# Two experts per layer cast to bf16 ahead instead of nine, in a two-layer mixer and mixture-of-experts trunk

### Which function is being tuned?

```python
for l in range(2):
    m = hybrid_mixer(x, w_in[l], ..., w_o[l])            # 4 head groups on x @ w_in, then @ w_o
    x = layer_norm(ALPHA * x + m, ln1_g[l], ln1_b[l])
    f = grouped_moe(x, router_w, router_b, exp_w_gate[l], exp_w_up[l], exp_w_down[l])
    x = layer_norm(ALPHA * x + f, ln2_g[l], ln2_b[l])

# mixer: z = x @ w_in (1024 -> 2048); spatial gating | conformer convolution of 31 taps |
#        pooling over 2, 4, 8, 16 | short gated convolution; RMS norm per group; @ w_o
# mixture: 16 experts in 4 groups, the best group of each token, top 2 inside it
for e in range(16):
    h = silu(xt @ w_gate[e]) * (xt @ w_up[e])            # 1024 -> 512
    y = y + dense_gates[:, e:e+1] * (h @ w_down[e])      # 512 -> 1024
```

### What was edited?

`PRE` is now experts 0 and 1 of each layer; the other 14 are cast on the way into SBUF in the expert stage. Up to four copies may be in flight instead of two, and they are issued early in each mixer. At the start, the folding of the pooling weights into the projection (was `pe_start`) goes in two pieces inside the mixer's order, the diagonal tap matrices of the convolution are built in four parts, ahead of the loads of the remaining projection weights, the output projection of layer 0 is loaded ahead of x, and that of layer 1 is scaled and stored in four pieces instead of two, with most of x loaded before. For layer 1 the four parts of the taps go between the experts 3 to 6. The orders of steps of all engines and the PSUM banks are set anew; the steps themselves are as before.

```diff
-PRE = [e for e in range(NE) if e % 2 == 0 or e == 1]
+PRE = [(0, 1), (0, 1)]
-NHALF = 2 * len(PRE)
+NHALF = [2 * len(p) for p in PRE]
@@ cast
-        if k >= 2:
-            pool.wait_ge(s["dcast%d" % (k % 2)], 16 * (k // 2))
+        if k >= 4:
+            pool.wait_ge(s["dcast%d" % (k % 4)], 16 * (k // 4))
@@ pool_mixer, layer 0 (cast(first + 0) .. cast(first + 7) between the steps of blocks 0 and 1; layer 1: four)
-            vpw(0, 0); rpw(0, 0); csum(0); vpw(0, 1); cadd(0); vpw(0, 2); rpw(0, 1); rpw(0, 2); feed(0, 0); sadd(0); cpw(0, 0)
...
+            csum(0); vpw(0, 0); cadd(0); vpw(0, 1); rpw(0, 0); vpw(0, 2); cast(first + 0); sadd(0); rpw(0, 1); cpw(0, 0); cpw(0, 1)
...
@@ pool_expert
-            direct = e + 2 < NE and e + 2 not in PRE
+            direct = e + 2 < NE and e + 2 not in PRE[l]
...
+            if 3 <= e < 7 and l + 1 < L:
+                pool_taps(l + 1, e - 3)
@@ pool_start
-        xload(0)
-        for q in (1, 0, 3):
+        xload(0)
+        pool.dma_start(out=wbuf[:, WCUT[1]:WCUT[2]], in_=wm_d[0, :, WCUT[1]:WCUT[2]]).then_inc(s["dw1"], 16)
...
+        for part in range(4):
+            pool_taps(0, part)
+        for q in (0, 3):
             pool.dma_start(out=wbuf[:, WCUT[q]:WCUT[q + 1]], in_=wm_d[0, :, WCUT[q]:WCUT[q + 1]]).then_inc(s["dw%d" % q], 16)
         xload(1)
@@ sp_start
         sp.wait_ge(s["dw1"], 16)
-        for i in tiles_in(0):
-            sp_x(i)
-        sp.wait_ge(s["dw3"], 16)
-        sp_fold(0)
-        for i in tiles_in(1):
-            sp_x(i)
+        sp_fold(0, range(8), 9)
+        for b in range(2):
+            for i in tiles_in(b):
+                sp_x(i)
...
-        sp_fold(1)
-        for i in (7, 8):
+        for i in range(7, 15):
             sp_x(i)
-        for h in range(2):
-            sp.wait_ge(s["a_fo"], 12 + 4 * h)
-            sp.dma_start(out=wm1_d[:, 16384 + h * 4096:20480 + h * 4096], in_=view(lnp, 2048, 4096, BF16)).then_inc(s["dwf"], 16)
-        for i in range(9, NT):
+        for r in range(4):
+            sp_fold(1, (2 * r, 2 * r + 1), 15)
+            sp.wait_ge(s["a_fo"], 10 + 2 * r)
+            if r:
+                sp.wait_ge(s["dwf"], 16 * r)
+            o = 16384 + r * 2048
+            sp.dma_start(out=wm1_d[:, o:o + 2048], in_=view(lnp, 2048 + r % 2 * 1024, 2048, BF16)).then_inc(s["dwf"], 16)
+        for i in (15, 16):
             sp_x(i)
@@ pe_mixer, layer 0
-            zp(0, 0); uv(0, 0); zc(0, 0); zc(0, 1); gate(0, 0); conv(0, 0); conv(0, 1); turnY(0, 0); uv(0, 1); zs(0, 0); cm(0)
+            wturn(0); zc(0, 0); zc(0, 1); wmul(0); wturn(1); conv(0, 0); wmul(1); conv(0, 1); zs(0, 0); zs(0, 1); uv(0, 0); cm(0)
```

More of the change, by code:

```diff
@@ L62 @@
[L62 to L83, removed]
+U_BANK = [[(4, 5, 4, 0), (1, 4, 3, 0), (0, 3, 4, 1), (4, 1, 4, 5), (5, 3, 0, 0)],
+          [(0, 1, 3, 0), (1, 2, 3, 1), (4, 2, 4, 2), (0, 2, 4, 3), (0, 3, 0, 0)]]
+Z_BANK = [[(0, 1, 2, 0), (5, 2, 3, 0), (1, 1, 2, 5), (2, 0, 3, 4), (4, 1, 0, 0)],
+          [(0, 2, 3, 0), (2, 3, 3, 3), (0, 5, 0, 3), (0, 2, 5, 2), (5, 0, 0, 0)]]
@@ new lines @@
+G_BANK = [[(1, 0, 3, 0), (0, 5, 4, 5), (3, 0, 5, 2), (0, 2, 2, 4), (0, 1, 0, 0)],
+          [(0, 5, 4, 0), (4, 0, 5, 3), (3, 1, 3, 5), (1, 0, 5, 1), (4, 1, 0, 0)]]
+P_BANK = [[(1, 5, 0, 0), (1, 2, 4, 3), (4, 1, 2, 5), (3, 3, 0, 5), (1, 2, 0, 0)],
+          [(0, 0, 3, 0), (4, 0, 5, 2), (5, 1, 4, 3), (2, 0, 4, 5), (4, 2, 0, 0)]]
+O_BANK = [[((5, 3), (0, 2), (3, 2), (0, 0)), ((5, 1), (4, 2), (2, 4), (5, 2)), ((3, 0), (0, 3), (5, 2), (3, 4)), ((1, 3), (1, 3), (2, 5), (4, 0)), ((2, 5), (0, 4), (0, 0), (0, 0))],
+          [((0, 0), (4, 3), (5, 1), (0, 0)), ((1, 0), (0, 1), (1, 5), (0, 2)), ((0, 4), (3, 1), (5, 0), (1, 3)), ((5, 0), (4, 3), (4, 1), (1, 4)), ((5, 3), (4, 1), (0, 0), (0, 0))]]
@@ new lines @@
+A_BANK = [[(0, 2), (3, 3), (2, 5), (0, 3), (0, 2)],
+          [(4, 0), (0, 3), (3, 2), (4, 2), (0, 4)]]
+T_BANK = [[(1, 3), (2, 5), (1, 3), (3, 5), (3, 1)],
+          [(5, 2), (5, 4), (5, 0), (1, 3), (1, 2)]]
+V_BANK = [[(3, 5), (2, 5), (2, 5), (2, 5), (0, 0)],
+          [(4, 2), (5, 5), (3, 0), (1, 4), (3, 3)]]
+C_BANK = [[(3, 1), (0, 2), (4, 2), (0, 4), (2, 1)],
+          [(0, 3), (0, 4), (1, 5), (4, 1), (5, 0)]]
+H_BANK = [[(0, 2), (2, 3), (0, 5), (3, 2), (4, 3)],
+          [(1, 1), (5, 0), (5, 4), (3, 3), (3, 1)]]
@@ L86, in tiles_in @@
+B_BANK = [[(3, 3), (0, 1), (4, 0), (0, 3), (0, 2)],
+          [(5, 0), (1, 2), (1, 1), (5, 0), (2, 5)]]
+M_BANK = [[3, 5, 1, 5, 2],
+          [2, 1, 3, 5, 3]]
+W_BANK = [[0, 2, 1, 1, 0],
+          [5, 2, 5, 1, 1]]
+S_BANK = [[2, 1, 3, 1, 4],
+          [4, 2, 0, 5, 0]]
+W_PART = [(4, 5, 1, 0), (2, 0, 1, 4)]
 def tiles_in(b):
@@ L114, in came @@
 def came(l, e):
[L116 to L120, removed]
+    pre = e in PRE[l]
+    m = sum((f in PRE[k]) == pre and f % 2 == e % 2 and (k, f) < (l, e) for k in range(l + 1) for f in range(NE))
+    return ("dg%d" if pre else "dgp%d") % (e % 2), ("dd%d" if pre else "ddp%d") % (e % 2), m
 def aseq(l, i):
@@ L361, in group @@
             ins.then_inc(sem, 1)
[L363 to L379, removed]
     def pe_mixer(l):
@@ L402, in have_x, with wturn, wmul @@
                 pe.wait_ge(s["dt%d" % (block_of(i) % 2)], 16 * (block_of(i) // 2 + 1))
+        def wturn(m):
+            pe.wait_ge(s["dident"], 48)
+            pe.wait_ge(s["dparp"], 96)
+            for j in range(2):
+                take("X%d" % j, "a_wt", 2 * m + j + 1)
+                for kc in range(8):
+                    ins = pe.transpose(out=pT[j][:, kc * 128:(kc + 1) * 128], in_=wcb(m, kc, j), identity=identb[:, :])
+                ins.then_inc(s["p_wt"], 1)
+        def wmul(m):
+            pe.wait_ge(s["a_wt"], 2 * m + 2)
+            for q in range(4):
+                bank = W_PART[m][q]
+                take(bank, "v_wp", 4 * m + q + 1)
+                for kc in (2 * q, 2 * q + 1):
+                    for j in range(2):
+                        o = (kc % 2) * 256 + j * 128
+                        ins = pe.matmul(B[bank][:, o:o + 128], wct(j, kc * 128, (kc + 1) * 128), pbd(m, j), start=True, stop=True)
+                ins.then_inc(s["p_wt"], 1)
         def turnE(c, k):
@@ new lines, in pe_mixer @@
+            turnA(0, 1); conv(1, 1); gate(1, 0); zs(1, 1); turnA(0, 2); cm(1); zb(1, 1); route(0); zp(1, 1); zp(1, 2); zp(1, 3)
+            gate(1, 1); cv(1); uv(1, 2); rank(0); uv(1, 3); turnY(1, 0); turnY(1, 1); gate(1, 2); zc(2, 0); zc(2, 1); pwm(1, 0)
+            pwm(1, 1); turnY(1, 2); pwm(1, 2); pwm(1, 3); gate(1, 3); turnC(1, 0); sm_(1); uv(2, 0); conv(2, 0); turnC(1, 1)
+            out(1, 0); out(1, 1); turnC(1, 2); zp(2, 0); conv(2, 1); turnC(1, 3); out(1, 2); turnA(1, 0); turnY(1, 3); cm(2)
@@ new lines, in pe_mixer @@
+            gate(2, 0); turnA(1, 1); out(1, 3); zs(2, 0); cv(2); turnA(1, 2); turnY(2, 0); zs(2, 1); uv(2, 1); zb(2, 0); zb(2, 1)
+            turnA(1, 3); zp(2, 1); zp(2, 2); zp(2, 3); route(1); pwm(2, 0); gate(2, 1); pwm(2, 1); pwm(2, 2); pwm(2, 3); rank(1)
+            sm_(2); turnC(2, 0); uv(2, 2); uv(2, 3); turnC(2, 1); out(2, 0); turnY(2, 1); zp(3, 0); turnC(2, 2); out(2, 1)
+            turnC(2, 3); gate(2, 2); zc(3, 0); gate(2, 3); uv(3, 0); turnA(2, 0); zc(3, 1); turnY(2, 2); uv(3, 1); gate(3, 0)
@@ L730, in ac_pow, with fold, act_mixer, wcopy @@
         ac(out, out, AF.Exp, scale=-0.5, sem=sem)
-    def act_start():
-        act.wait_ge(s["v_init"], 2)
-        act.wait_ge(s["dconst"], 96)
-        for l in range(L):
+    def fold(l, r):
+        act.wait_ge(s["dwo"], 128 if l == 0 else 160 + 32 * r)
+        if l == 0 and r == 0:
+            act.wait_ge(s["dconst"], 96)
+        if l and r == 0:
+            act.wait_ge(s["v_wp"], 8)
+        if l and r >= 2:
+            act.wait_ge(s["dwf"], 16 * (r - 1))
+        for kc in (2 * r, 2 * r + 1):
+            ac(wo(kc, 0, 1024) if l == 0 else wfo(kc % 4), xtile(9 + kc if l == 0 else 15 + kc % 2), AF.Identity, scale=mg(l, kc), sem=s["a_fo"])
+    def act_mixer(l):
+        def wcopy(m):
             for j in range(2):
-                act.wait_ge(s["p_wt"], 6 * l + j + 1)
+                act.wait_ge(s["p_wt"], 6 * m + j + 1)
                 ac_copy(wct(j, 0, 1024), pT[j][:, :], s["a_wt"])
[L740 to L748, removed]
         def castE(c, k):
@@ new lines, in act_mixer @@
+            castA(4, 1); copyA(4, 0); copyA(4, 1); rtanh(4)
+        else:
+            castE(0, 0); castE(0, 1); copyE(0, 0); copyE(0, 1); castE(0, 2); zcast(0, 0); copyE(0, 2); zcast(0, 1); castE(1, 0)
+            zcast(0, 2); tanh(0, 0); tanh(0, 1); copyE(1, 0); castE(1, 1); sq2(0, 1); cout(0, 0); cout(0, 1); copyE(1, 1); castE(1, 2)
+            sg(0, 0); sq2(0, 2); copyE(1, 2); castE(1, 3); csq(0, 0); csq(0, 1); sg(0, 1); copyE(1, 3); castE(2, 0); zcast(1, 0)
+            clx(0); zcast(1, 1); copyY(0, 1); silu(0, 0); ssq(0, 0); tanh(1, 0); silu(0, 1); ssq(0, 1); tanh(1, 1); cout(1, 0)
```

(119 more changed lines are left out.)

324 lines of the change are left out of this document (127 added, 197 removed).

### Where does the old version spend its time?

One profiled execution on the slowest core, in us unless ns is written; L12 is line 12 of the kernel. 1 busy time (PEld: TensorE's weight loads), 2 busy tenths in 40 slices (PEclk: granted clock), 3 DMA queues, 4 the chain that ended last, 5 costly groups with the idle time before them and its releaser, 6 DMA issues.

```text
span 2131.7 us, 27530 instructions; the slowest of 8 cores (2093.8 to 2131.7 us)
## 1 busy us (share of the span) xinstructions
PE 1287.5 (60%) x7534; PEld 694.7 (33%) x7534; DVE 1047.3 (49%) x2282; ACT 555.2 (26%) x950; POOL 504.1 (24%) x644
## 2 busy tenths in 40 slices
PE   3463466747507777787213565969851989999300
PEld 2231233324304344344101332434531545455100
DVE  4132645357633343344523755666663343434598
ACT  1232404123402122121100415344431212122122
POOL 4011222222320141111223212232421111111244
PEclk8786788878758899999556686979765877878655
DMA  9798999992256989999999999210124698888661
GB/s 173 221 194 203 176 128 107 115 130 34 107 142 184 235 216 243 238 247 252 211 178 151 119 109 118 52 42 1 42 100 143 187 256 253 224 234 234 223 226 79
DMA packets 85141, 347.85 MB, mean 163 GB/s; under 512 B 10928, under 2 KB 26032, under 8 KB 68656
## 3 DMA queue, kind: packets, MB, share of 16 engines
...
HBM read 372.23 MB, written 148.23 MB: 244 GB/s over the span
## 4 chain that ended last, share of the span: by engine, by line
DMA 42%; DVE 20%; PE 19%; issue 7%; SPq 4%; ACT 3%; POOL 2%; another core or an unknown queue 2%; DVEq 1%; POOLq 0%; ACTq 0%
DMA ew<-exp_w 21%; DMA yg<-s_scr,s_ysl 11%; PE pb L704 7%; PE pb L359 5%; PE pb L681 5%; DVE s_xtok L1001 4%; DVE s_scr L1006 3%; SPq L1749 2%; DMA s_xtok<-yg 2%; DMA s_xy<-xg 2%; DMA s_xtok<-wm 2%; DVE s_xtok L1012 2%; DMA s_wbuf<-wm 2%; DVE s_sm L1032 2%
## 5 line engine op out<-in xcount | busy, mean ns | idle before, releaser
L704 PE MATMUL pb<-s_xy,s_wbuf 128*128 128x352 bf16 x2048 | 359.9, 336 | 8.4 <-DMA s_wbuf<-exp_w 5.7
L359 PE MATMUL pb<-s_wbuf,s_xy 128*128 128x512 bf16 (+1 forms) x1064 | 266.6, 414 | 115.9 <-ACT s_xy L725 52.5
L725 ACT COPY s_xy<-pT 128x1024 bf16<-128x1024 bf16 (+3 forms) x212 | 172.8, 815 | 387.7 <-PE pT L666 182.0
L681 PE MATMUL pb<-s_wbuf,s_scrb 128*128 128x512 bf16 (+1 forms) x768 | 219.8, 438 | 85.2 <-DVE s_scrb L1001 54.3
L704 PEld LDWEIGHTS pb<-s_xy,s_wbuf 128*128 128x128 bf16 x2048 | 208.4, 104 | 128.5 <-issue 10.3
L1692 POOL DMA_INDIRECT yg<-s_scr,s_ysl x96 | 91.8, 956 | 516.6 <-DVE s_scr L1006 488.7
L359 PE MATMUL pb<-s_xy,s_wbuf 128*128 128x512 bf16 (+2 forms) x800 | 175.9, 380 | 34.1 <-ACT s_scr L725 30.0
L359 PEld LDWEIGHTS pb<-s_wbuf,s_xy 128*128 128x128 bf16 x1064 | 116.1, 112 | 244.2 <-issue 184.7
L1012 DVE SCALAR_TENSOR_TENSOR s_xtok<-s_xtok,s_sm,s_lnp 128x1024 f32<-128x1024 f32 x100 | 130.9, 1309 | 103.1 <-POOL s_sm L1492 91.2
L1006 DVE TENSOR_SCALAR s_scr<-pb,s_gsl 128x512 f32<-128x512 f32 (+1 forms) x192 | 143.9, 749 | 66.9 <-PE pb L681 57.6
L1001 DVE TENSOR_TENSOR s_scrb<-s_scr,pb 128x352 bf16<-128x352 f32 x128 | 66.7, 521 | 221.1 <-ACT s_scr L719 215.1
...
## 6 DMA issues: line engine op xcount, KB each, us to landing
...
s_xy<-xg SPq DMA_DIRECT2D x32, 516.0 KB, 10.7
...
```

Source lines behind the costliest of these rows:

```text
L359: ins = pe.matmul(out, a, b, start=n == 0, stop=n == len(pairs) - 1)
L681: ins = pe.matmul(B[4 + nh][0:nj, :], scrb[:, h0 + fc * CAP + j * 128:h0 + fc * CAP + j * 128 + nj], wbuf[:, base + 8192 + fc * 1024 + nh ...
L704: ins = pe.matmul(bank[:, 0:CAP], wbuf[:, w0 + kc * 512 + fc * 128:w0 + kc * 512 + (fc + 1) * 128], xgT(k, kc * CAP, (kc + 1) * CAP), star ...
L725: A.done(act.copy(out=out, in_=in_), sem)
```

### What were the times without the change?

| | us |
|---|---|
| median of 3 runs | 2129.85 |
| lowest, highest | 2121.12, 2130.89 |
| profiled execution's own time | 2132.72 |
| span of its slowest core (core 3) | 2131.7 |
| spans of the 8 cores | 2093.8 to 2131.7 |

### What was predicted before the run?

Copies casting experts ahead were taken to bound much of both mixers. From 2130 us, 174 came off for the mixers and 105 was added for f32 reads in the expert stages: 2061 us, range 1990 to 2125.

### Did it help?

The edit saved 3.3% of the run time.

| | before | after |
|---|---|---|
| median us | 2125.48 (2117.86 to 2130.89, 4 runs) | 2054.59 (2047.83 to 2061.62, 4 runs) |
| ratio, with 95% interval | | 0.967 [0.962, 0.972] |

The account below looks back on a forecast made before the run.

Parts of the forecast that it names:

- The mixers' gain: Both mixers together: 174 us shorter, from 62 in layer 0, 15 for the new start and 97 in layer 1.
- the busy share of an undisturbed stretch, 0.78: Both mixers: without copies PE is busy 78 of 100 us, so 333 instead of 395 us and 468 instead of 600.
- The step that failed: Both mixers: casting experts ahead bounds much of them; 28 of 36 half-expert copies removed, 440 us of DMA time.
- GpSimd's waits for its own copies: Mixers: only two copies are in flight, and GpSimd's other work queues behind them; no separate size given.
- The start: Start of the kernel: folds in pieces and projection weights' folding loads sooner, put at -15 us as an estimate.
- The expert stages: Both expert stages: 14 experts read in f32, 6.3 MB instead of 3.15; 140 us, idle DMA time takes 35, so +105.
- The price: Expert stages: the added reads move at 315 GB/s of memory traffic, a pair's 13.7 MB in about 43.5 us before.
- The way to a slower kernel: Expert stages: f32 reads hold scatters and loads back, +170 us; mixers give only 110; 2190 us; chance of slower 0.11.

### Why the prediction came out near the time, and where its reason was wrong

The main cause of the measured outcome: the mixers lost 193 us (56.9 and 136.4 on core 3) and the expert stages grew by 105 (45.1 and 60.4), a net of -88 on that core and -71 in the median. What freed the mixers is that copies from f32 to bf16 no longer delay the transfers they wait for. The change does this twice over, by fewer copies and by other places for them, and each alone is enough for much of it. With the kernel before left as it was but for the place of its copies in GpSimd's order and four in flight, all nine experts still copied, the mixers lost 112 us and the time was 0.946 of before; with nothing but fewer copies they lost 155 us, the expert stages grew by 96, and it was 0.986. With the four remaining copies of mixer 1 moved back in front of the gathers, the new kernel went from 0.967 to 0.988.

**The mixers' gain was forecast at 174 us and was 193, and that it came near is luck in part.** The prediction took PE's work after the first long copies at the busy share of an undisturbed stretch, 0.78. It put this work at 260 and 365 us, where the trace has 229 (225 to 629 us) and 345 (1036 to 1637 us). And the share of 0.78 did not hold to the end of a mixer: after the change PE was busy 237 of 347 us in mixer 0 after 225 us and 314 of 483 in mixer 1, 0.68 and 0.65. With the right work the sum would have promised 65 us more than it did, and the lower share works the other way. The granted clock moved too: the same 1983 recorded matmuls of mixer 1 took PE 345 us at 0.73 before and 314 us at 0.84 after. The parts did not come out: fewer copies alone, in the old order, gave 78.7 us in mixer 0 and 76.0 in mixer 1, against 62 and 97 forecast. The rest of the change gave +21 and -60.

**The step that failed is the reason: that the number of copies is what costs, by the DMA time they take, and that taking 28 of 36 away is what frees the mixers.** The places of the copies and the new orders of mixer 1 stood in the sum with nothing. In the old places fewer copies did gain about what was forecast for them, 155 of 159 us. But with the new start and orders and nine experts copied again, the DMA engines were full (1.00) in 400 to 500 us and PE was still busy 83 of 100 us, where before it was 59 in a like stretch; both mixers together were only 44 us longer than with two copied (22 and 21). That kernel took about 1955 us, 0.926 of before. So, in the new start and orders, cutting the copies from nine experts to two does not gain: it saves 44 us in the mixers, gives away 127 us in the expert stages, where 7 more experts of each layer are read in f32 (434 and 420 us against 373 and 354), and makes the kernel slower by about 4% (0.967 against 0.926). The change is faster than before in spite of its name.

**GpSimd's waits for its own copies were named as part of the cost.** The profile before shows 205.1 us of them, in 25 waits, and eight pieces on the chain. With eight copies in flight the waits were gone and the time was 1.000 of before [0.998, 1.002]. A long wait on the chain was real, but taking it away only let the next holder of the same delay show: the gathers of mixer 1 still took 145 us from first to last (148 before), and GpSimd's waits for their first halves were 104.8 us (93.7 before).

**How the place of a copy costs time.** At the start of mixer 1, GpSimd gathers the experts' results, block by block, and the second half of a gather waits for the first. Behind it in GpSimd's order stand the powers that VectorE needs for the layer norm. A copy issued in front makes the gather land later. First to last gather took 148 us in the kernel before, 104 with its copies moved behind, and 95 in the kernel after, 137 with four copies in front again; VectorE's waits for GpSimd's powers were 91.2, 38.9, 11.0 and 37.5 us. In mixer 0 what waits is the scatters of rows: ScalarE's waits for them between 180 and 600 us were 66.9 us before, 35.0 with the copies moved and 13.6 with fewer copies alone. There the copies were spread out and not put behind anything, and no run parts what that gave by single transfers. By the Trainium skill, page DMA: Bandwidth & Descriptors, section Issuing engines are not separate DMA queues, DMAs of all issuing engines end up on the same 16 DMA engines and interleave. Copies and gathers here both come from GpSimd, so the stretched gathers (148 us against 95) agree with it for one issuing engine only.

**The start was put at -15 us, and with the new orders of mixer 0 it cost time.** PE did 62.4 us of work in the first 200 us after the change, 84.0 before; over all traces it was 61 to 70 us with the new start and 84 to 92 with the old. With two experts copied in both, mixer 0 took 551 us with the old start and orders and 572 with the new. The misses of +36 here and of -60 in mixer 1, whose new order was not in the sum at all, partly cancelled. In mixer 0 no run parted the start from the orders.

**The expert stages were forecast at +105 us and measured +105.5.** The price held: 16.9 MB read from and written to memory for a pair of experts at the 315 GB/s of before is 53.6 us, and a pair took 52.7 us with the DMA engines at 1.01. Reading a bf16 copy for the 28 experts, with the same transfers otherwise, cut a pair to 35.5 us and a scatter on the chain from 17 to 8 us; so the loads and not a fixed latency of the scatters set the pace. It does not part the bytes from the cast, since that kernel had neither, nor from reading one expert's weights over and over. By the Trainium skill, page DMA: Bandwidth & Descriptors, section Specifications, memory gives a core about 358 GB/s; the pairs here had 314 (13.7 MB in 43.6 us) before and 321 (16.9 in 52.7) after, below it.

**The way to a slower kernel** was given as 12 us more for each of the 14 experts no longer copied and little gain in the mixers. For each of the 14 it was 7.5 us (105.5 over 14), and the mixers gave more than forecast.

What stays open: the share of the new orders of PE, VectorE and ScalarE in the gain, and with it why mixer 1 with nine copies takes 504 us in the new orders and 565 in the old with the copies moved. The moved copies do not stand in quite the same places, and the steps of all engines differ; no run parts these.
